# Hybrid mixer block: shift and scale made in two halves, four projection chunks accumulated in two parts

## The edit

The shift and scale weights are loaded in two halves of their columns (the channels 0 to 511, then 512 to 1023 of both), into the six upper slots of the ring. Between the two the rows 0 to 511 of the first four chunks of w_in are loaded, behind them their rows 512 to 1023. Once the first half of shift and scale is applied, TensorE sums the first half of the contraction of chunks 0 to 3 in four banks; then it makes the second half of shift and scale, the narrow product, and the rest of the four chunks. Each of the four banks is cleared first with a one-row matmul of zeros of 512 columns, and both parts accumulate on it. Two row blocks at a time are summed in the four column groups of the array, and a matmul against a two-column constant both transposes and adds them. The condition is transposed by itself, before the other parameters; the bias comes as parameter columns. Chunk 2 goes to bank 4 and chunk 3 to bank 5; chunks 4 to 9 alternate between banks 0 and 3.

```diff
-order += [("in0", 0), ("baT", 2), ("in1", 3), ("gc", 2), ("gcrow0", 6), ("gcrow1", 7)]
-order += [(f"in{n}", 4 if n == 2 else (0, 3)[n % 2]) for n in range(2, 10)]
+order += [("adaA", 1), ("modA", 2), ("adaB", 1), ("modB", 2), ("ba", 2)]
+order += [("in0", 0), ("in1", 3), ("in2", 4), ("in3", 5), ("baT", 2), ("gc", 2), ("gcrow0", 6), ("gcrow1", 7)]
+order += [(f"in{n}", (0, 3)[n % 2]) for n in range(4, 10)]
...
+            load_ada(0)
+            for n in range(PARTIAL):
+                load_in(n, slice(0, 4))
+            load_ada(1)
+            for n in range(PARTIAL):
+                load_in(n, slice(4, KD))
...
+            def ada_pair(half, pair):
+
+                n, name = 4 * half + pair, f"ada{'AB'[half]}"
+                if pair == 0:
+                    open_bank(pe, name)
+                pe.wait_ge(ada_loaded[n % HALF], 32 * (n // HALF + 1))
+                for kk in range(2):
+                    for g in range(2):
+                        q = 2 * kk + g
+                        mm = pe.matmul(bank_of(name)[32 * q:32 * q + 32, :], c_bc[:, 2 * pair + kk, :],
+                                       ada_half(n)[:, kk, g], start=pair == 0, stop=pair == KD // 2 - 1)
...
+            def turn_mod(half):
+
+                name = f"mod{'AB'[half]}"
+                wait_evac(pe, f"ada{'AB'[half]}")
+                open_bank(pe, name)
+                for j in range(4):
+                    mm = pe.matmul(bank_of(name)[:, 2 * j:2 * j + 2], mod[:, half, P * j:P * j + P],
+                                   cst[:, C_PAIR:C_PAIR + 2], start=True, stop=True)
+                ended(mm, name)
...
+            def clear(n):
+
+                open_bank(pe, f"in{n}")
+                pe.matmul(bank_of(f"in{n}")[:, :], ones[0:1, 0:P], lru_ws[0:1, 0:512], start=True, stop=False)
+
+            def project_rows(n, rows):
+
+                pe.wait_ge(half_loaded[n] if rows.start == 0 else pre_loaded[n], 16)
+                w = ring[:, n % HALF, :].rearrange("p (k m) -> p k m", k=KD)
+                for half in range(2):
+                    for k in range(rows.start, rows.stop):
+                        mm = pe.matmul(bank_of(f"in{n}")[:, 256 * half:256 * half + 256],
+                                       w[:, k, 128 * half:128 * half + 128], hT[:, k, :],
+                                       start=False, stop=k == KD - 1 and half == 1)
+                if rows.stop == KD:
+                    ended(mm, f"in{n}")
...
+            for pair in range(XT_AT, KD // 2):
+                ada_pair(0, pair)
+            turn_mod(0)
+            pe.wait_ge(S["pool_chain"], 1)
+            for n in range(2):
+                clear(n)
+            wait_evac(pe, "modA")
+            for j in range(2):
+                wait_evac(pe, f"xT{j}")
+            position[0] = PARTIAL
+            for n in range(PARTIAL):
+                if n >= 2:
+                    clear(n)
+                project_rows(n, slice(0, 4))
+            for pair in range(KD // 2):
+                ada_pair(1, pair)
+            turn_mod(1)
+            wait_evac(pe, "modB")
+            keep_warm("ba", 4)
...
             pe.wait_ge(S["ba_in"], 16)
             open_bank(pe, "ba")
             narrow("ba", SEQ, w_ba, hT[:, :, :])
-            project(0)
+            project_rows(0, slice(4, KD))
             wait_evac(pe, "ba")
             open_bank(pe, "baT")
...
             ended(mm, "baT")
-            project(1)
-            project(2)
+            for n in range(1, PARTIAL):
+                project_rows(n, slice(4, KD))
...
-            for n in range(3, 10):
+            for n in range(PARTIAL, 10):
                 project(n)
...
+            def mod_half(half):
+
+                name = f"ada{'AB'[half]}"
                 wait_full(v, name)
...
+                evacuated(v.tensor_copy(mod[:, half, :], bank_of(name)[:, :]), name)
...
+                v.sem_inc(S["mod_ready"], 1)
+                for k in range(4 * half, 4 * half + 2):
...
-            for k in range(4, KD):
+            for k in (2, 3, 6, 7):
                 name = f"xT{k // 2}"
+                a.wait_ge(S["mod_ready"], k // 4 + 1)
```

More of the change, by code:

```diff
@@ L43 @@
 ROW_LOADS = 4 * 7
-XT_AT = 4
+C_ROWS = KD
+PARTIAL = 4
+XT_AT = 2
 SCATTER_AT = 2
@@ L68 @@
 C_LEVEL = C_FOLD + 32
+C_PAIR = C_LEVEL
+C_LEVEL = C_PAIR + 2
 CONSTS = C_LEVEL + LEVELS * P
@@ L71 @@
 FIRST = 0
-R_C = 0
-R_NORM_MIX = R_C + KD
+R_NORM_MIX = 0
 R_GCONV = R_NORM_MIX + KD
@@ L82 @@
 R_NORM_W = R_LAM + LT
-PARAMS = R_NORM_W + 1
+R_BADA = R_NORM_W + 1
+PARAMS = R_BADA + 2 * KD
 HALF = 6
@@ L90 @@
 IN_G = IN_X + 2 * LW
-STREAM = [("ada", 0, k) for k in range(KD)]
-STREAM += [("in", 256 * j, 0) for j in range(6)]
+STREAM = [("in", 256 * j, 0) for j in range(6)]
 STREAM += [("in", IN_X + 256 * j, 0) for j in range(4)]
@@ L113, in constants @@
     a[:, C_ONES:C_ONES + P] = 1
+    a[:, C_PAIR:C_PAIR + 2] = s % 64 == 32 * c[:, :2]
     a[:, C_SLOT:C_SLOT + 2 * C64] = np.tile(np.arange(C64), 2)
@@ L126, in bank_plan @@
 def bank_plan():
-    order = [("params", 0), ("xT0", 4), ("xT1", 5), ("xT2", 6), ("xT3", 7), ("ada0", 1), ("modcol", 2), ("ba", 2)]
-    order += [("in0", 0), ("baT", 2), ("in1", 3), ("gc", 2), ("gcrow0", 6), ("gcrow1", 7)]
-    order += [(f"in{n}", 4 if n == 2 else (0, 3)[n % 2]) for n in range(2, 10)]
+    order = [("cT", 2), ("params", 0), ("xT0", 4), ("xT1", 5), ("xT2", 6), ("xT3", 7)]
+    order += [("adaA", 1), ("modA", 2), ("adaB", 1), ("modB", 2), ("ba", 2)]
+    order += [("in0", 0), ("in1", 3), ("in2", 4), ("in3", 5), ("baT", 2), ("gc", 2), ("gcrow0", 6), ("gcrow1", 7)]
+    order += [(f"in{n}", (0, 3)[n % 2]) for n in range(4, 10)]
     order += [("k0", 4), ("k1", 5), ("q0", 6), ("q1", 7), ("v0", 2), ("v1", 4)]
@@ L230, in hybrid_block @@
         stage = lru_ws[0:PARAMS, 1024:1024 + P]
+        stage_c = lru_ws[0:C_ROWS, 1024 + P:1024 + 2 * P]
         wa_bd, wx_bd = view(lru_ws, 0, (LT, P)), view(lru_ws, 512, (LT, P))
@@ L288, in hybrid_block @@
         sil = col(280, KD)
+        scaled_gain = col(616 + 8, KD)
         logit = view(small, 288, (TT, E))
@@ L297, in hybrid_block @@
         evac = [sem(f"bank_evacuated{i}") for i in range(8)]
+        ada_loaded = [sem(f"ada_loaded{i}") for i in range(HALF)]
+        half_loaded = [sem(f"half_loaded{i}") for i in range(PARTIAL)]
+        ada_read = sem("ada_read")
         pre_loaded = [sem(f"pre_loaded{i}") for i in range(HALF)]
@@ L301, in hybrid_block @@
         w_used = [sem(f"w_used{i}") for i in range(SLOTS)]
-        names = """const_in stage_in x_in bias_in bias_late masks_in ba_zero ba_in norm_in y_zero row_in gate_w_in
-            router_in late_in b2_in b1_in dve_chain act_chain pool_chain sqrt_x xn_ready sig_c cb_ready ba_read sp_in sp_exp g_ready gbc_ready
+        names = """const_in stage_in c_in x_in bias_late masks_in ba_zero ba_in norm_in y_zero row_in gate_w_in
+            router_in late_in b2_in b1_in dve_chain act_chain pool_chain sqrt_x xn_ready sig_c cb_ready mod_ready ba_read sp_in sp_exp g_ready gbc_ready
             diff_ready decay_ready conv_sig qkv_ready z_sig ss_ready rs_sqrt kn_ready U0_ready mask_ready
@@ L343, in hybrid_block, with ada_half @@
         block = ctx.enter_context(nc.Block())
+        def ada_half(n):
+            return ring[:, HALF + n % HALF, :].rearrange("p (k g m) -> p k g m", k=2, g=2)
         def release(n):
@@ L374, in _, with load_ada, load_in @@
             load_rows(sp, R_LCONV_B, lru_conv_b[0])
-            sp.dma_start(x_sb[:, 0, :], x[0, 0:P, :]).then_inc(S["x_in"], 16)
             load_rows(sp, R_BA, lru_b_a[0])
-            load_rows(sp, R_BX, lru_b_x[0])
-            sp.dma_start(x_sb[:, 1, :], x[0, P:2 * P, :]).then_inc(S["x_in"], 16)
-            load_rows(sp, R_LAM, lru_lambda[0])
+            for t in range(TT):
+                sp.dma_start(x_sb[:, t, :], x[0, t * P:t * P + P, :]).then_inc(S["x_in"], 16)
+            def load_ada(half):
+                for pair in range(KD // 2):
+                    n = 4 * half + pair
+                    if n >= HALF:
+                        sp.wait_ge(ada_read, n - HALF + 1)
+                    for kk in range(2):
+                        rows = w_ada[0, (2 * pair + kk) * P:(2 * pair + kk + 1) * P, 0:2 * D]
+                        sp.dma_start(ada_half(n)[:, kk], rows.rearrange("p (g h m) -> p g h m", g=2, h=2)[:, :, half])\
+                            .then_inc(ada_loaded[n % HALF], 16)
+            def load_in(n, rows):
+                at = STREAM[n][1]
+                sp.dma_start(ring[:, n % HALF, :].rearrange("p (k m) -> p k m", k=KD)[:, rows],
+                             w_in[0, P * rows.start:P * rows.stop, at:at + 256].rearrange("(k p) m -> p k m", p=P))\
+                    .then_inc(half_loaded[n] if rows.start == 0 else pre_loaded[n], 16)
+            load_ada(0)
[4 more added lines that the diff above has]
+                load_in(n, slice(4, KD))
             for n, (kind, a, b) in enumerate(STREAM):
```

(87 more changed lines are left out.)

## The computation

```python
c_act = jax.nn.silu(c)                                  # c: (1, 1024)
mod = c_act @ w_ada[l] + b_ada[l]                       # w_ada: (1024, 6144)
shift_m, scale_m, gate_m, shift_f, scale_f, gate_f = split(mod, 6)
h = rms_norm(x, norm_mix[l]) * (1.0 + scale_m) + shift_m    # x: (256, 1024)
proj = h @ w_in[l]
q, k, v, z, b_in, a_in, xb, yb, g_gdn, g_lru = split(proj)
# q, k, v: causal convolution of width 4 and silu, then a gated delta rule of 4 heads
# xb, yb: causal convolution, RG-LRU recurrence, gelu gate
x = x + gate_m * (merged @ w_out[l])
h = rms_norm(x, norm_ffn[l]) * (1.0 + scale_f) + shift_f
x = x + gate_f * moe_ffn(h, ...)                        # top 4 of 32 experts
return rms_norm(x, norm_final)
```

## Where the time went without the edit

| | before |
|---|---|
| median of 3 runs | 1358.36 us (1357.8 to 1358.9) |
| span of the profiled execution | 1358.2 us |
| PE busy | 1303.9 us (96%) |
| DVE busy | 363.6 us (27%) |
| ACT busy | 192.6 us (14%) |
| chain that ended last, PE's share | 93% |
| DMA rate over the span | 342 GB/s |

### Profiler output for the unedited kernel

How to read it: one execution, slowest core, us unless ns; L and a number is a source line. 1 busy time by engine, 2 the same in 40 slices (tenths; PEclk the granted TensorE clock), 3 DMA queues, 4 the chain that set the end, 5 groups by cost and what they waited for, 6 DMA issues and landing times.

```text
span 1358.2 us, 17615 instructions
## 1 busy us (share of the span) xinstructions
PE 1303.9 (96%) x6851; PEld 648.9 (48%) x6851; DVE 363.6 (27%) x785; ACT 192.6 (14%) x312; POOL 43.4 (3%) x32
## 2 busy tenths in 40 slices
PE   5999999999999999999999999999999999999997
PEld 2888788856344333333433333344333333433332
DVE  0663231334222222222222222222222222222223
ACT  1304321112011100000110000011100000110002
POOL 0002520000000000000000000000000000000000
PEclk9999999998999999999999999999999999999999
DMA  9953566775999999997599999999939999999991
GB/s 342 278 155 124 188 246 232 213 261 226 371 419 418 418 416 417 417 418 318 196 401 415 416 417 419 418 418 418 418 144 340 420 418 419 418 418 417 417 417 56
DMA packets 107591, 465.01 MB, mean 342 GB/s; under 512 B 10545, under 2 KB 35218, under 8 KB 71698
## 3 DMA queue, kind: packets, MB, share of 16 engines
q1 hardware_dynamic: 102352, 459.96, 85.4%
q10 hardware_dynamic: 5090, 4.49, 1.3%
q0 software_dynamic: 128, 0.26, 0.1%
HBM read 461.80 MB, written 1.05 MB: 341 GB/s over the span
## 4 chain that ended last, share of the span: by engine, by line
PE 93%; ACT 4%; DMA 2%; DVE 1%; issue 0%; SPq 0%; ACTq 0%; DVEq 0%
PE bank L844 35%; PE bank L878 18%; PE bank L482 10%; PE bank L771 9%; PE bank L830 5%; PE bank L857 5%; PE bank L504 3%; PE bank L674 2%; PE bank L705 2%; DMA ring<-in_w_ada 2%; ACT gatesT L1577 2%; PE bank L471 1%; ACT gatesT L1575 1%; PE bank L862 1%; PE bank L502 0%
## 5 line engine op out<-in xcount | busy, mean ns | idle before, releaser
L844 PE MATMUL bank<-ring,gatesT 128*64 128x512 f32 x2176 | 489.6, 597 | 0.4 <-issue 0.4
L844 PEld LDWEIGHTS bank<-ring,gatesT 128*64 128x64 f32 x2176 | 150.6, 137 | 326.5 <-issue 326.5
L878 PE MATMUL bank<-ring,gatesT 128*64 128x512 f32 x1088 | 241.0, 595 | 24.9 <-ACT gatesT L1577 24.9
L878 PEld LDWEIGHTS bank<-ring,gatesT 128*64 128x64 f32 x1088 | 75.1, 137 | 168.9 <-issue 135.9
L482 PE MATMUL bank<-hT,ring 128*128 128x256 f32 x640 | 140.8, 379 | 0.0
L1291 DVE TENSOR_TENSOR x_sb<-x_sb,bank 128x512 f32<-128x512 f32 x136 | 84.3, 681 | 206.8 <-PE bank L830 206.8
L1571 ACT ACTIVATE gatesT<-gatesT 128x512 f32<-128x512 f32 x34 | 21.4, 629 | 828.5 <-DVE gatesT L1310 828.5
L771 PE MATMUL bank<-gatesT,h 128*128 128x64 f32 x1120 | 131.2, 275 | 0.0
L771 PEld LDWEIGHTS bank<-gatesT,h 128*128 128x128 f32 x1120 | 129.5, 194 | 0.1
L482 PEld LDWEIGHTS bank<-hT,ring 128*128 128x128 f32 x640 | 120.4, 190 | 16.2 <-issue 0.4
L1324 DVE TENSOR_TENSOR gatesT<-bank,area 128x512 f32<-128x512 f32 x34 | 23.5, 691 | 315.7 <-PE bank L878 315.7
(11 more groups left out here) (267 smaller groups left out, 629.3 us busy)
## 6 DMA issues: line engine op xcount, KB each, us to landing
ring<-in_w SPq DMA_DIRECT2D x384, 1024.0 KB, 10.3
ring<-in_w_ada SPq DMA_DIRECT2D x24, 1024.0 KB, 8.5
ring<-in_w_in SPq DMA_DIRECT2D x20, 1024.0 KB, 5.5
ring<-in_w_out SPq DMA_DIRECT2D x4, 1024.0 KB, 10.3
ring<-in_w_branch_gdn SPq DMA_DIRECT2D x4, 512.0 KB, 4.9
ring<-in_w_branch_lru SPq DMA_DIRECT2D x4, 512.0 KB, 6.0
area<-modreg ACTq DMA_DIRECT2D x28, 64.0 KB, 7.5
x_sb<-in_x SPq DMA_DIRECT2D x2, 512.0 KB, 6.1
```

The source lines that it names most:

```text
L844: mm = pe.matmul(bank[bU[half]][64 * group:64 * group + 64, :], hsel[:, k, :], w[:, at:at + 512], start=k == 0, stop=k == KD - 1)
L878: mm = pe.matmul(bank[bY][64 * group:64 * group + 64, :], actT[:, k % 4, 64 * (k // 4):64 * (k // 4) + 64], w[:, kk, 512 * group:512 * gro ...
```

## On the chip

Run time went up by 0.72%.

The change makes the kernel slower: 1368.28 us (1367.63 to 1370.83, 4 runs) against 1358.28 us (1357.8 to 1358.9, 4 runs), a ratio of 1.0072 with a 95% interval of 1.0058 to 1.0087. The direction is the one forecast; the size is not: 10.0 us were measured where 4.1 were forecast, outside the range.

A forecast was written before the change was run, and what follows sets the result against it. TensorE's projections, ending with chunk 9, were taken to bound the kernel: VectorE frees the bank at 86.0, plus 27.6 gives 113.6, 4.1 us later than before, so 1362.5 us, range 1359.0 to 1365.0.

The forecast's parts named there:

- wait 6.7 us for the bank of chunk 4: TensorE reaches chunk 6 at 79.3 us, but VectorE needs the bank of chunk 4 until 86.0: a 6.7 us wait.
- VectorE's work from the first convolution to the end of chunk 4's: VectorE's convolutions through chunk 4 need 26.8 us with little slack, running from 59.2 to 86.0 us.
- the end of the narrow product: After four second-half weight groups of 1.06 us, a 3.2 us chain and 1.07 us of product: 48.9 us, against 37.7 before.
- The 3.2 itself: Chain from the last shift-and-scale matmul to the first projection, estimated at 3.2 us instead of 4.6; half projections start at 24.9.
- the chain from the narrow product to the first convolution: 10.3 us: 3.45 for a half projection, 0.5 for baT, 6.3 for the softplus chain; first convolution at 59.2 us.
- The step that failed: Chunks 6 to 9 on TensorE, after the wait for the bank, take 27.6 us and end at 113.6.
- The strongest way to the other side: VectorE's order leaves the bank free in time, TensorE's own sum stands, and the time is 1355.8 us.
- TensorE's own sum: TensorE without the bank wait: remaining halves 13.8, small products 2.7, six chunks 41.5 after 48.9; ends at 106.9, 2.6 us earlier.

## Afterwards

### Why the direction was right and the size was wrong

**The main cause.** The half projections, put ahead of the second half of shift and scale, delay the narrow product from 37.7 to 50.9 us. The decay and, behind it, VectorE's eight convolutions hang on that product, and VectorE has no slack to make up 10 us: TensorE then stands 7.15 us for the PSUM bank of chunk 4, and its four next chunks take 29.8 us instead of 27.6, as the granted clock is 0.50 over the first 4 us of them. Two runs show it from both sides. With chunks 6 and 7 in two other banks and nothing else changed, the kernel took 1360.2 us instead of 1368.3 (ratio to before 1.0007, interval 0.9998 to 1.0017). With VectorE alone held up some 10 us in the kernel before (and chunk 3 in the bank that it has after the change), it took 1368.2 us. The halves are not the cause: with shift and scale in halves but whole projections behind both, and the cumulated decay ahead of chunk 3 as before the change, the kernel took 1359.3 us against 1359.6 for the kernel before.

**Where the overlap's gain went.** Some 13.8 us of projections were to move into the time in which the second half of the weights lands. The new front adds up to the trace's number: the first half projection starts at 26.17; four halves take 14.40, two clearing matmuls 2.10, the second half's matmuls 3.62, the second chain with the narrow product 4.57, and that is 50.86. Against 37.74 it is 13.1 us later, for about 13.8 us done ahead. TensorE reaches chunk 4 at 67.6 us (two chunks of 6.91 ahead of 81.43, where the wait begins) where it had reached it at 68.0 (61.12 + 6.91): the overlap is worth 0.4 us even without a wait. It moved work ahead of a dependent chain and then paid for that chain a second time, with the weights' matmuls no longer hidden behind their transfers.

**The steps of the prediction.**

- The prediction said that TensorE would wait 6.7 us for the bank of chunk 4 ahead of chunk 6, since the late narrow product makes VectorE late. The wait was 7.15 us, at that chunk and for that bank: the mechanism is right. That the size is near too comes of two errors that hang on the same late product and mostly cancel: TensorE came to chunk 6 at 81.43 us instead of 79.3, and VectorE freed the bank at 88.56 instead of 86.0.
- It put VectorE's work from the first convolution to the end of chunk 4's at 26.8 us. It was 26.7 (61.86 to 88.56). Right.
- It put the end of the narrow product at 48.9 us. It was 50.9. The terms were too small by 2.0 us: the first half projection started 1.3 late, the halves took 0.6 more and the clearing matmuls 0.4, the second chain with the narrow product 0.3, less 0.6 on the second half's matmuls. Of the 1.3, 0.8 is that the matmuls on the first half's weights ended at 22.43 instead of 21.7: TensorE's program has the transposes of the input ahead of the last two groups, and they ran until 20.27. The other 0.5 is the chain, 3.74 us instead of 3.2; the forecast had only two clearing matmuls on the path, but those of chunks 0 and 1 stand ahead of the first half projection and ended at 26.17, some 0.3 after its input was ready (25.88). The 3.2 itself came from a chain of 4.6 us before the change that the forecast called the way to the first projection; it led to the narrow product, and the projection came 1.07 us later.
- It put the chain from the narrow product to the first convolution at 10.3 us. It was 11.0. The half projection took 3.65 instead of 3.45. ScalarE, which copies the narrow product's result, was still issuing eleven transfers that stand between the scaled input and that copy in its program, so the copy started only at 54.04 us and the load of ScalarE's function table behind it ended at 55.72. Before, a whole projection of 7.1 us covered both; a half one covers the copy and not the table load, and VectorE's small operations, which need what follows on it, took 6.67 us instead of 6.32.
- **The step that failed** is the last term: four chunks of 6.91 us behind the wait, 27.6 us. They took 29.80, the largest miss of the sum. The sum treated the wait as a mere pause, but the granted clock stood at 0.50 for the first 4 us behind it, and the four chunks took 2.2 us more. Next come the narrow product, put 2.0 us too early, and the chain behind it, 0.7 too short. With these three put right the sum gives 118.4 us for the end of chunk 9 (50.86 + 11.0 + 26.7 + 29.8), which is what the trace has (118.38), and not 113.6. The measured time is 3.3 us above the range, so no one of the three explains the miss alone.
- The strongest way to the other side, that VectorE would leave the bank free in time and the kernel take 1355.8 us, did not come about. Even with the wait taken away the kernel was not faster than before (1360.2 us). In its trace the narrow product ended at 52.40 us, 3.5 later than forecast, partly for stretches of lower clock in the front, and chunk 9 ended at 110.78 instead of the 106.9 of TensorE's own sum.

The Trainium skill says, in "TensorE: Matmul & The Clock Gate", section "HAM oscillation — how this bites in real kernels", that a wait of the engine lets the clock gate fall, and that the work behind the wait starts at the lower clock. The trace agrees: granted clock 0.50 behind the 7.15 us, against 1.00 through the same chunks before. One run differs: with idle matmuls in most of the wait and a pause of 1.90 us left, the work behind it started at 1.00, and the clock fell to 0.50 about a microsecond later.

The Trainium skill also says, in "PSUM — Partial Sum Buffer", section "The four PSUM rules", that the first matmul of an accumulation clears the written marks of the whole bank, so that two groups open in one bank cannot both begin that way. The half projections keep two groups of 256 columns open in each bank, and the change gives each bank one clearing matmul over all 512 columns. The trace has all four of these on the chain, the first two at 1.91 us together and the others at 1.05 us each; what would happen without them no run here shows.

**What stays open.** The end of chunk 9 moved by 8.9 us and the span by 7.8. The router's stretch, late in the mixer, runs at a low granted clock in both, but at different places: 318 to 330 us at a mean of 0.57 before, 320 to 330 at 1.00 and 330 to 345 at 0.77 after. The median of the times moved by 10.0, more than the two profiled spans; that is nearly all accounted for by the executions that were profiled, the one of before some 1.7 us slower than its median and the one after 0.4 us faster. What the faster executions of before do otherwise no trace here shows. Why the granted clock falls is open as well: it fell in each of the four traces with a wait ahead of chunk 6, but in two kernels with the front of the change it also fell at about 26 us, with no idle time of more than 0.8 us in the 8 us before, and the trace of the change itself has no such fall there.

### What to carry to other kernels

Before work is put ahead of a stage, list all that hangs on the stage, other engines included. A narrow product of 1 us that starts another engine's long chain weighs more than the 13.8 us of matmuls moved ahead of it; and the engine with that chain has to be asked for its slack, which is read from the idle time in front of its rows. When an engine is late, look at which buffer it still holds when the other one comes round: here two free banks brought the ratio to before from 1.0072 to 1.0007. Count a wait of TensorE as more than its length: each of the four here was followed by 1.9 to 3.2 us of slower matmuls.

### What the runs showed of the hardware that was not expected

- A wait of 1.90 us, behind 22 matmuls of 128 columns at full clock, was followed by a granted clock of 0.50 all the same. It came about 1 us after the restart and lasted some 3 us. Waits of 1.90, 3.04, 6.63 and 7.15 us ahead of the same four chunks made them 1.9 to 3.2 us longer than 27.6, not in the order of their length.
- A clearing matmul of one row and 512 columns took 1.05 us on the chain (the first two, back to back, 1.91), where two projection matmuls of 256 columns took 0.86 (6.91/8): the single row saved nothing. Where the other 0.1 to 0.2 us come from is not known.
- With the shift and scale rows loaded in pieces of 2 KB instead of 8 KB, the rate in the window from 20 to 30 us was 386 GB/s instead of 402. Some small loads beside them differ too.
